# Second layer: attention by query tiles, projection by token rows, the norm on rows

**Trace summary.** The page is one execution under the profiler, slowest core; times in us unless marked ns, Lnnn a source line. Parts: engine busy times, 40 slices in busy tenths (PEclk is TensorE's granted clock), DMA queues, the critical chain, the costliest instruction groups (busy, mean ns, idle before and its releaser), DMA issues.

```text
span 780.1 us, 18941 instructions
## 1 busy us (share of the span) xinstructions
PE 698.7 (90%) x7595; PEld 440.5 (56%) x7596; DVE 307.3 (39%) x932; ACT 214.0 (27%) x561; POOL 30.6 (4%) x46
## 2 busy tenths in 40 slices
PE   5999789979989999996889999977988999999995
PEld 4887458655545545552348547755854555555541
DVE  0899741373222222220344106873138122222226
ACT  1641360242222222220131113566023322222211
POOL 0000000020000000000200001010010000000001
PEclk9999899989999999997899999999997999999998
DMA  9999233404799799999799000030004994935944
GB/s 292 362 392 380 53 136 115 156 0 162 283 382 401 261 400 372 355 364 348 289 387 350 1 0 2 1 135 1 1 1 174 399 397 178 404 144 176 406 174 159
DMA packets 86815, 175.37 MB, mean 225 GB/s; under 512 B 7776, under 2 KB 21705, under 8 KB 86777
## 3 DMA queue, kind: packets, MB, share of 16 engines
q1 hardware_dynamic: 72912, 157.36, 54.7%
q0 software_dynamic: 2528, 9.57, 3.3%
q10 hardware_dynamic: 11337, 7.93, 3.3%
HBM read 163.06 MB, written 11.80 MB: 224 GB/s over the span
## 4 chain that ended last, share of the span: by engine, by line
PE 64%; DMA 17%; DVE 8%; ACT 3%; issue 3%; ACTq 2%; POOL 1%; SPq 0%; DVEq 0%; POOLq 0%
DMA ring<-in_moe_w 16%; PE ps L733 14%; PE ps L754 8%; PE ps L529 7%; PE ps L651 4%; PE ps L623 4%; PE ps L634 4%; PE ps L850 4%; PE ps L869 3%; PE ps L705 2%; PE ps L716 2%; PE ps L797 2%; PE ps L562 1%; PE ps L547 1%; POOL xT L482 1%
## 5 line engine op out<-in xcount | busy, mean ns | idle before, releaser
L733 PE MATMUL ps<-ring,work 128*32 128x256 f32 x2816 | 166.3, 388 | 18.2 <-DMA ring<-in_moe_w 10.7
L733 PEld LDWEIGHTS ps<-ring,work 128*32 128x32 f32 x2816 | 96.9, 112 | 80.3 <-issue 31.2
L959 ACT ACTIVATE work<-ps 128x256 f32<-128x256 f32 (+5 forms) x164 | 57.1, 365 | 237.2 <-PE ps L754 100.9
L1495 DVE TENSOR_TENSOR work<-work,ps 64x256 f32<-64x256 f32 x44 | 18.7, 424 | 206.9 <-ACT work L1070 187.6
L754 PE MATMUL ps<-ring,work 128*32 128x256 f32 x1408 | 90.1, 384 | 0.2 <-DMA ring<-in_moe_w 0.2
L1256 DVE SCALAR_TENSOR_TENSOR work<-work,wdw 128x272 f32<-128x272 f32 x150 | 65.1, 493 | 1.0
L705 PE MATMUL ps<-tok,work 128*32 128x256 f32 (+1 forms) x928 | 64.6, 385 | 0.9 <-DVE work L1478 0.9
L529 PE MATMUL ps<-xT,ring 128*128 128x272 f32 x256 | 59.1, 393 | 0.3 <-DVE xT L1233 0.3
L754 PEld LDWEIGHTS ps<-ring,work 128*32 128x32 f32 x1408 | 38.8, 109 | 36.1 <-DVE work L1497 13.0
L529 PEld LDWEIGHTS ps<-xT,ring 128*128 128x128 f32 x256 | 48.5, 190 | 10.3 <-DVE xT L1233 0.4
L1070 ACT ACTIVATE work<-ps 64x256 f32<-64x256 f32 x42 | 15.8, 376 | 89.3 <-PE ps L733 89.3
(11 more groups left out here) (250 smaller groups left out, 754.4 us busy)
## 6 DMA issues: line engine op xcount, KB each, us to landing
ring<-in_moe_w SPq DMA_DIRECT2D x120, 1024.0 KB, 12.0
ring<-in_conv_w_pw SPq DMA_DIRECT2D x12, 1024.0 KB, 12.2
ybuf<-work ACTq DMA_DIRECT2D x42, 128.0 KB
ybuf<-const POOLq DMA_DIRECT2D x2, 2560.0 KB, 9.4
ring<-in_kv_w_k SPq DMA_DIRECT2D x4, 1024.0 KB, 9.2
ring<-in_kv_w_v SPq DMA_DIRECT2D x4, 1024.0 KB, 10.8
ring<-in_attn_w_q SPq DMA_DIRECT2D x4, 1024.0 KB, 11.4
ring<-in_attn_w_o SPq DMA_DIRECT2D x4, 1024.0 KB, 10.8
```

The lines of the kernel that those rows point to most:

```text
L733: last = pe.matmul(ps[SLOTS * q:SLOTS * (q + 1), 0, 0:256], xTg[:, k, :], w[:, k, (q % 2) * 256:(q % 2 + 1) * 256], start=(k == 0), stop=( ...
L959: return act.activation(dst, src, ACT.Copy)
```

**Old kernel.**

| | before |
|---|---|
| time, median of 3 (us) | 783.45 (781.33 to 783.9) |
| the profiled execution: its own time, its span (us) | 782.14, 780.1 |
| TensorE busy, share of the span | 90% |
| VectorE, ScalarE, GpSimd busy | 39%, 27%, 4% |
| chain that ended last: TensorE, DMA, VectorE, ScalarE | 64%, 17%, 8%, 3% |

**Reference program.**

```python
q = rope(h @ w_q)                                  # 8 heads x 2 components x 64
s = where(mask, q @ k.T * scale, -big)             # per head and component
p = softmax(s)
o = (p[:, :, 0] - lam * p[:, :, 1]) @ v
o = rmsnorm(o, subln_g) * (1.0 - lam_init)         # per head
m = o.reshape(B, L, D) @ w_o
h = layernorm(ALPHA * h + m, post_ln_g[1, 0], post_ln_b[1, 0])
g_idx = argmax(h @ w_group + b_group)              # then the top 2 of 4 experts in it
f = sum over chosen experts of c * (silu(h @ w1) * (h @ w3)) @ w2
out = layernorm(ALPHA * h + f, post_ln_g[1, 1], post_ln_b[1, 1])
```

**Modification.** The units go tile by tile: all heads of tile 0, then all of tile 1. A head's queries are projected whole in one unit, in two alternating banks, and the scores read the 64 rows of one component from queries and keys without zero-padded copies. The division by the softmax sum of the first component is done when the output is moved. Tile 0's heads are scaled and turned, the stream is added and the projection is begun in steps between tile 1's units. The projection gives token rows (128 tokens by 512 columns) and the residual is added into the same banks by matmuls with a scaled identity. Row statistics, the norm and a new way to the logits (raw rows through the router, then mean and deviation put in) stand in place of the norm over channels. At the start, the input's three tiles are waited for one by one, and the identity is loaded ahead of the other constants. The core of the diff:

```diff
-            sp.dma_start(tok[0:META, 0, :], a["meta_tokens"]).then_inc(sem("in_x"), 16)
-            sp.dma_start(tok[META:P, 0, :], a["x"][0, 0:P - META, :]).then_inc(sem("in_x"), 16)
-            sp.dma_start(tok[:, 1, :], a["x"][0, P - META:2 * P - META, :]).then_inc(sem("in_x"), 16)
+            sp.dma_start(tok[0:META, 0, :], a["meta_tokens"]).then_inc(sem("in_x0"), 16)
+            sp.dma_start(tok[META:P, 0, :], a["x"][0, 0:P - META, :]).then_inc(sem("in_x0"), 16)
+            sp.dma_start(tok[:, 1, :], a["x"][0, P - META:2 * P - META, :]).then_inc(sem("in_x1"), 16)
             sp.wait_ge(sem("tok_zero"), 1)
-            sp.dma_start(tok[0:META, 2, :], a["x"][0, 2 * P - META:SEQ, :]).then_inc(sem("in_x"), 16)
+            sp.dma_start(tok[0:META, 2, :], a["x"][0, 2 * P - META:SEQ, :]).then_inc(sem("in_x2"), 16)
...
-            experts(1, [hold("m_ready1", 8)])
+            sp.wait_ge(sem("pv_ready"), UNITS)
+            sp.dma_start(gain_rows, a["post_ln_g"][1, 0:1, :].broadcast_to([P, D])).then_inc(sem("in_lnrow"), 16)
+            sp.wait_ge(sem("o_turned"), 4)
+            sp.dma_start(bias_rows, a["post_ln_b"][1, 0:1, :].broadcast_to([P, D])).then_inc(sem("in_lnrow"), 16)
+            experts(1, [hold("r_made", 4)])
...
+            pe.wait_ge(sem("in_ident"), 16)
             for j in range(3):
                 rows = min(P, T0 - j * P)
+                pe.wait_ge(sem(f"in_x{j}"), 32 if j == 0 else 16)
...
+            def queries(c):
                 w = brick(QB + c // 4).rearrange("p (k n) -> p k n", k=NC_)
-                pe.wait_ge(*arrived(QB + c // 4, part))
-                if part == 0 and c > 0:
-                    pe.wait_ge(sem("kq_moved"), NC_ + c)
-                for k in range(4 * part, 4 * part + 4):
-                    last = pe.matmul(ps[:, 1, 0:SEQ], w[:, k, (c % 4) * P:(c % 4 + 1) * P],
+                pe.wait_ge(*arrived(QB + c // 4, 0))
+                pe.wait_ge(*arrived(QB + c // 4, 1))
+                if c < 2:
+                    pe.wait_ge(sem("v_moved"), c + 3)
+                else:
...
+            def scores(n):
+                h, i = unit(n)
+                pe.wait_ge(sem("rope_ready"), NC_ + (h + 1 if i == 0 else HEADS))
+                if n >= 2:
+                    pe.wait_ge(sem("scores_moved"), n - 1)
                 for c in range(2):
-                    last = pe.matmul(scores_of(i)[:, c, :], qz[:, 2 * (h % 2) + c, i * P:(i + 1) * P],
-                                     kT[:, h, 0:KEYS[i]], start=True, stop=True)
+                    r = slice(HEAD_DIM * c, HEAD_DIM * (c + 1))
+                    last = pe.matmul(scores_of(n)[:, c, :], qT[r, h, i * P:(i + 1) * P],
+                                     kT[r, h, 0:KEYS[i]], start=True, stop=True)
...
+            def turn_heads(i):
+                pe.wait_ge(sem("o_scaled"), 1 + 2 * i)
+                if i == 0:
+                    pe.wait_ge(sem("kq_moved"), NC_ + HEADS)
...
+            def add_stream(i):
+                for k in range(NC_):
+                    pe.matmul(r_bank(i, k // 4)[:, (k % 4) * P:(k % 4 + 1) * P],
+                              xT[:, k, META + i * P:META + (i + 1) * P], cst("scaled_ident"),
+                              start=(k % 4 == 0), stop=False, skip_group_check=True)
+            def project_rows(i, half, heads):
+                w = brick(OB + half).rearrange("p (k n) -> p k n", k=NC_)
+                for k in heads:
+                    if i == 0 and k % 4 == 0:
+                        pe.wait_ge(*arrived(OB + half, k // 4))
+                    if i == 1 and half == 0 and k % 4 == 0:
+                        pe.wait_ge(sem("oT_ready"), 2 + HEADS // 4)
+                    last = pe.matmul(r_bank(i, half), oT[i][:, k, :], w[:, k, :], start=False, stop=(k == HEADS - 1),
+                                     skip_group_check=True)
+                if heads[-1] == HEADS - 1:
+                    last.then_inc(sem("r_made"), 1)
+            def turn_rows(j, half):
+                pe.wait_ge(sem("r_moved"), 2 * j + half + 1)
+                for c in range(4):
+                    last = pe.transpose(turned_rows(j, half)[:, c * P:(c + 1) * P],
+                                        tok[:, j, (4 * half + c) * P:(4 * half + c + 1) * P], ident)
+                last.then_inc(sem("tok_turned"), 1)
+            def logits_of(j, half):
+                pe.wait_ge(sem("rT_ready"), 2 if j == 0 else 3 + half)
+                for k in range(4 * half, 4 * half + 4):
+                    last = pe.matmul(raw_logits_of(j), rT[j][:, k, :], wr[:, 1, k, :], start=(k == 0), stop=(k == NC_ - 1),
+                                     skip_group_check=True)
+                if half == 1:
+                    last.then_inc(sem("logits_ready"), 1)
+            LEAD = 3
+            for c in range(LEAD):
+                queries(c)
+            pe.wait_ge(sem("kq_moved"), NC_)
             scores(0)
             for u in range(UNITS + 2):
                 if u + 1 < UNITS:
                     scores(u + 1)
-                if u // 2 + 3 < HEADS:
-                    queries(u // 2 + 3, u % 2)
+                if u + LEAD < HEADS:
+                    queries(u + LEAD)
+                if 6 <= u <= 10:
+                    if u == 6:
+                        pe.wait_ge(sem("kq_moved"), NC_ + HEADS - 1)
+                    keep_warm(6, 1)
+                if u == 11:
+                    turn_heads(0)
+                if u == 12:
+                    pe.wait_ge(sem("oT_ready"), 2)
+                    add_stream(0)
+                if 13 <= u <= 16:
+                    project_rows(0, 0, range(2 * (u - 13), 2 * (u - 13) + 2))
+                if 16 <= u <= 17:
+                    project_rows(0, 1, range(2 * (u - 16), 2 * (u - 16) + 2))
                 if 1 <= u <= UNITS:
                     turn_probs(u - 1)
                 if u >= 2:
                     values(u - 2)
-            keep_warm(4, 4)
-            for i in range(2):
-                pe.wait_ge(sem(f"o_scaled{i}"), 1)
-                for q in range(2):
-                    for c in range(4):
-                        last = pe.transpose(ps[:, 2 * i + q, c * P:(c + 1) * P], otok[:, 4 * q + c, i * P:(i + 1) * P], ident)
-                    last.then_inc(sem("o_turned"), 1)
-            pe.wait_ge(sem("oT_ready"), 4)
-            project_and_norm(1, OB, oT, lambda k: None)
-            post_norm_and_route(1)
...
+            act.dma_start(const[:, 0:P], a["consts"][:, 0:P]).then_inc(sem("in_ident"), 16)
...
+            act.dma_start(const[:, P:late], a["consts"][:, P:late]).then_inc(sem("in_const"), 16)
...
+            def head_roots(i):
+                act.wait_ge(sem("o_squared"), HEADS * (i + 1))
+                mine = slice(HEADS * i, HEADS * (i + 1))
+                act.activation(orms[:, mine], osum[:, mine], ACT.Sqrt, bias=cst("eps"), scale=1.0 / P).then_inc(sem("ostd_ready"), 1)
+            def move_output(n):
+                h, i = unit(n)
+                act.wait_ge(sem("pv_ready"), n + 1)
+                act.activation(otok[:, h, i * P:(i + 1) * P], output_of(n), ACT.Copy, scale=rden[:, n % 4, 0:1])
+                act.activation(turned(n)[:, 0:P], output_of(n), ACT.Square, scale=rden[:, n % 4, 0:1],
+                               accum_out=osum[:, n:n + 1]).then_inc(sem("o_squared"), 1)
...
+                if u == HEADS + 1:
+                    head_roots(0)
...
+            def move_rows(j, half):
+                act.wait_ge(sem("r_made"), 2 * j + half + 1)
+                move(tok[:, j, half * 512:(half + 1) * 512], r_bank(j, half)).then_inc(sem("r_moved"), 1)
...
+                if l == 1:
+                    normalise(1, 1)
...
+            def difference(n):
+                i, b, d = n // HEADS, n % 2, n % 4
                 w = KEYS[i]
-                dve.wait_ge(sem("exp_ready"), 2 * u + 2)
-                step(dve.reciprocal(rden[:, b, :], den[:, b, :]))
-                step(dve.tensor_tensor(r2[:, b:b + 1], rden[:, b, 1:2], nlam, ALU.mult))
-                step(dve.tensor_scalar(prob[:, b, 0:w], prob[:, b, 0:w], rden[:, b, 0:1], None, ALU.mult))
+                dve.wait_ge(sem("exp_ready"), 2 * n + 2)
+                if n >= 4:
+                    dve.wait_ge(sem("o_squared"), n - 3)
+                step(dve.reciprocal(rden[:, d, :], den[:, d, :]))
+                step(dve.scalar_tensor_tensor(r2[:, b:b + 1], rden[:, d, 1:2], nlam, den[:, d, 0:1], ALU.mult, ALU.mult))
                 dve.scalar_tensor_tensor(prob[:, b, 0:w], prob[:, b, T0:T0 + w], r2[:, b:b + 1], prob[:, b, 0:w],
                                          ALU.mult, ALU.add).then_inc(sem("pd_ready"), 1)
-            for u in range(2 * HEADS + 1):
-                if u < 2 * HEADS:
+            def head_rroots(i):
+                mine = slice(HEADS * i, HEADS * (i + 1))
+                dve.wait_ge(sem("ostd_ready"), i + 1)
```

(206 more changed lines are left out.)

106 lines of the change are left out of this document (42 added, 64 removed).

**Estimate beforehand.** The prediction took one serial path in the second layer, from attention through router choice to the chosen expert's first weights, to set the time. Its sum, -20.5 - 1 + 10 - 1.5, gave -13, so 770.5 us, between 761 and 779.

**Outcome.** Run time went down by 1.4%.

| | before | changed |
|---|---|---|
| time, median of 4 runs (us) | 782.39 (781.19 to 783.9) | 771.94 (769.4 to 772.71) |
| ratio to before, 95% interval | | 0.9861 [0.9834, 0.9888] |
| the profiled execution: span (us) | 780.1 | 769.6 |
| TensorE, VectorE, ScalarE, GpSimd busy | 90%, 39%, 27%, 4% | 91%, 39%, 27%, 2% |
| chain that ended last: TensorE, DMA, VectorE, ScalarE | 64%, 17%, 8%, 3% | 65%, 19%, 7%, 3% |

What follows compares the result with a forecast made beforehand.

Steps and rivals of the forecast that it cites:

- The tail: 20.5 us saved: From attention's end to the router's choice: 48.8 us before, about 28 us after, tile 0's projection being largely done inside the loop.
- Its 0.85 us for a matmul of 512 columns: In the tail: the rest of tile 0's projection takes 3.4 us at 0.85 us per 512-column matmul.
- its premise that the end moves with the choice: Second layer: the expert's weight transfer starts only when the router's choice is known, so shifting the choice shifts the end.
- The loop: 70 us against 59, 11 lost: Attention loop: whole-head queries in five units, inserted matmuls, table changes and scaling lengthen it from 59 to 70 us.
- Its own figures: Attention loop: about 5 us a unit for five, later near 2.5 (tile 0) and 3.2 (tile 1), some 7 for additions.
- An earlier start of the loop, 1 us: Before the attention loop: an earlier start by 1 us wins back part of the 11 us the loop loses.
- The choice, 1 us net: Router choice: 2 us faster without GpSimd's scaling beside it, against 1 us for the extra normalising.
- The start, 1.5 us: Kernel start: turning the input by pieces, not waiting for all until 8.65, gains perhaps 1.5 us, carried on by TensorE.
- The rival, a loop longer by 26 us: Attention loop: 16 us of inserted matmuls plus table changes stretch it by 26, not 11; 786 us; chance of slower 0.08.

**Why the prediction was right.**

The change made the kernel 10.45 us faster (782.39 to 771.94); the forecast was 770.5, 13 us below the 783.45 known then. The main cause of the outcome is that the path from the last attention unit (one head, one tile of queries) to the router's choice, called the tail here, fell from 48.6 to 28.2 us. More than half of that is tile 0's output projection and its stream, which now run between tile 1's units: with the clock held, the tail was 39.5 us without this overlap and 28.6 with it. The attention loop gave 14.1 of the 20.4 us back.

Three kernels whose loop ran at full clock show what shortens the tail. Head by head, with the projection behind the loop as token rows, the tail was 45.9 us, the loop 56.3 and the time 774.46. By tiles, with tile 0's projection and stream still behind the loop, they were 39.5, 62.3 and 773.76: the order by tiles alone shortens the tail by 6.4, lengthens the loop by 6.0, and is worth nothing clear of noise. With that work between tile 1's units they were 28.6, 67.3 and 766.36: the overlap is worth 7.4 us by the medians and 5.8 by loop and tail of the traces. (All three loops carry warm-up matmuls, whose result is not used, to hold the clock, the first two also in the units where the third has the projection; what these add to a loop was not measured.) Put back behind the loop in the changed kernel as it is, that work cost 8.9 us (780.81, as long as before within its interval, 0.9993 [0.9966, 1.002]), but there the clock of the loop's last 16.7 us also fell to 0.52.

- *The tail: 20.5 us saved.* Right, 20.4: 28.2 us against the forecast's 28. Its 0.85 us for a matmul of 512 columns held: eight of them, sixteen records, took 7.13 us, 0.89 each. So did its premise that the end moves with the choice: from the first weights' DMA to the end it was 186.4 us before and 186.2 after.
- *The loop: 70 us against 59, 11 lost.* Right in kind, 3 us too small: 72.8 against 58.7. Its own figures (five units at 5 us, three at 2.5, eight at 3.2, and 7 for the inserted work) add up to 65, so 5 of the 70 had no term. What it did not foresee is TensorE's clock. When all heads' queries are projected in the first five units, the unit behind them, unit 5, leaves TensorE two gaps of 0.76 us, and the granted clock then stood at 0.52 for 13.6 us. With one warm-up matmul of 1.1 us put into the first gap, the clock stayed at 1.00, three units took 8.0 us in place of 13.6, the loop was 67.3 us and the kernel took 766.36 us. So the fall cost 5.6 us, a third of what the kernel would have gained. At full clock the loop was 8.7 us over before, not 11. That the time came within 1.5 us of the forecast is in part luck, then: with that matmul in the gap the gain was 16.0 us, 3 more than forecast.
- *An earlier start of the loop, 1 us.* 1.5 us: the queries of three heads ran without waits, in 10.56 in place of 12.07.
- *The choice, 1 us net (2 won, 1 lost to more normalising).* 1.6 us: 8.80 in place of 10.44. Up to its first matmul it took 4.7 in place of 7.0, and from there 4.1 in place of 3.5.
- *The start, 1.5 us.* Not borne out: the input was turned 3.2 us earlier, but the first projection then waited 1.95 us for its weights. At the first query 0.8 us was left, and kernels with this same start differed by 2.3 us there.
- *The rival, a loop longer by 26 us.* It did not come: 14.1 us, and 8.7 at full clock. There the projection inside the loop cost the loop 5.1 us (67.3 against 62.3, with warm-up matmuls in its place) and spared the tail 10.9 (28.6 against 39.5).

The accounts close in another way too. Head by head, with the projection behind the loop as token rows and the clock held, the kernel took 774.46 us: 7.9 us of the gain need no order by tiles. The traces place them in the row path (the tail 45.9 in place of 48.6), a loop at full clock without the copies into zero-padded buffers (56.3 in place of 58.7), the queries and the quicker choice; these were not run one by one, and neither was the kernel before with its clock held. The order by tiles with its overlap takes off 8.1 more (to 766.36), and the fall of the clock puts 5.6 back. How much of the 2.4 us of the loop is the held clock and how much the missing copies stays open.

The Trainium skill, "TensorE: Matmul & The Clock Gate", section "What's actually happening", says that TensorE's clock has two levels, 1.2 and 2.4 GHz, and follows how busy the engine has been. The trace agrees on the levels: 0.50 to 0.52 and 1.00 of full speed, and the same scores at 0.85 and 0.52 us. The other half it bears out only in part: the clock fell behind two gaps of 0.76 us and stayed up when the first was filled, but once down it stayed at 0.52 for 13.6 us in which TensorE was busy throughout.

**What to carry to other kernels.**

Work that is moved into a loop is worth what it spares behind the loop less what it lengthens the loop; take both from the stage's own first and last rows, not from busy shares. When work is drawn together at a loop's front, look at the units just behind it: here two gaps of 0.76 us on TensorE were followed by half its clock for three units, and one matmul placed in the first gap was worth 5.6 us, while taking out the five placed after it changed nothing clear of noise (770.86 against 771.94). When a run is to isolate one part, look at its granted clock first: two of the runs here differed in the clock as well, and their loops could be compared only once the clock was held.

**What the runs showed of the hardware.**

The clock stayed low for 13.6 us although TensorE was busy for all 13.60 of them, and for 19.8 us in the run without warm-up matmuls; in the run with the projection behind the loop it was back after some 4 us. How long a fall lasts could not be told from the rows ahead of it. Nor does the length of a gap tell whether the clock falls: the changed kernel has a longer one some nine us after the clock was back, and the granted clock was 1.00 from 513.90 to 546.47 us:

```profile
523.02 0.55 PE L918 MATMUL ps<-const,work 128*128 128x128 f32 x3 [1.17 <-DVE work L1753]
```

Small VectorE operations were slow beside GpSimd. In the timeline of the kernel before, GpSimd multiplies from 581.50 to 586.4, and VectorE's first operations of the choice stand so:

```profile
581.50 4.93 POOL L482 TENSOR_TENSOR xT<-xT,work 128x512 f32<-128x512 f32 x4 [64.62 <-PE ps L662]
...
583.25 0.16 DVE L1329 TENSOR_REDUCE small<-small 128x2 f32<-128x8 f32 x1
583.45 0.57 DVE L1330 TENSOR_TENSOR small<-small 128x8 f32<-128x8 f32 x1
584.05 1.19 DVE L1331 TENSOR_TENSOR small<-small,const 128x8 f32<-128x8 f32 x1
...
587.24 0.17 DVE L1330 TENSOR_TENSOR small<-small 128x8 f32<-128x8 f32 x1
587.44 0.17 DVE L1331 TENSOR_TENSOR small<-small,const 128x8 f32<-128x8 f32 x1
```

In the changed kernel, where GpSimd rests:

```profile
574.64 0.16 DVE L1445 TENSOR_REDUCE small<-small 128x2 f32<-128x8 f32 x1
574.83 0.17 DVE L1446 TENSOR_TENSOR small<-small 128x8 f32<-128x8 f32 x1
575.03 0.17 DVE L1447 TENSOR_TENSOR small<-small,const 128x8 f32<-128x8 f32 x1
```

The operations with two inputs took 0.57 and 1.19 us in place of 0.17; the reduction with one input took 0.16 in both. The last two rows of before are the same operations less than a microsecond after GpSimd was done: 0.17 each. A third, at 585.47, took 0.99. Together that is 2.2 us, of which 0.6 were lost again to more normalising further on in the choice, which leaves the 1.6 us by which it became quicker. The Trainium skill, "VectorE: DVE Perf Modes", section "Two Vector instructions with no wait between them", notes that a VectorE operation with two SBUF inputs reads its second one through an interface that it shares with GpSimd. The rows fit that: 0.57 to 1.19 us beside GpSimd, 0.17 without it.
